# Three moves in the order of a two-layer trunk: squares, norm powers, final scalings

## The diff under test

Half of slab 1's squares (tiles 0 to 3) go beside slab 1's output products 4 to 6; the other four stay among slab 0's first four gates, and slab 1's sums follow each gate at once instead of two places later. In layer 1 the power for the next slab's norm goes to the first group of a slab's projections. Of slab 6's final scalings, numbers 2 and 3 go behind the last slab's last residual, and 4 to 7 behind its statistics; the last row is put into the other half of its buffer, so that it need not wait for these scalings.

```diff
-            more = {6: ("xrow", l, 1)} if n == 0 else {end - 46: ("xpow", l, n + 1), end - 43: ("xrow", l, n + 1)}
+            more = {6: ("xrow", l, 1)} if n == 0 else {0: ("xpow", l, n + 1), end - 43: ("xrow", l, n + 1)}
...
         put(i, ("gate", l, n, c))
         if n == 0:
-            put(i, ("hcast", l, 1, c), ("gsq", l, 1, c))
-            put(i + 2, ("gsum", l, 1, c))
+            if c < 4:
+                put(i, ("gsum", l, 1, c), ("hcast", l, 1, c), ("gsq", l, 1, c + 4))
+            else:
+                put(i, ("gsum", l, 1, c), ("hcast", l, 1, c))
...
-                    put(i + 7 + c2, ("final", l, n, c2))
+                    put(i + (10 + 3 * (c2 // 4) if n == NG - 2 and c2 > 1 else 7 + c2), ("final", l, n, c2))
...
             more += [("hcast", l, 0, k) for k in ((2 * c - 4, 2 * c - 3) if 2 <= c < 6 else ())]
+            more += {4: [("gsq", l, 1, 0), ("gsq", l, 1, 1)], 5: [("gsq", l, 1, 2)], 6: [("gsq", l, 1, 3)]}.get(c, [])
             out1.append((1.93, 1.0, [("out", l, 1, c)] + more))
...
                 elif kind == "frow":
-                    if s[2] > 0:
+                    if s[2] == NG - 1:
+                        ac.wait_ge(*C.at("dwide", "gate", 1, NG - 2, 7))
+                    elif s[2] > 0:
                         ac.wait_ge(*C.at("dwide", "final", 1, s[2] - 1, 7))
                     ac.wait_ge(*C.at("prow", *s))
-                    ac.act(RB[:, 1, :], PS[BANK[s]], AF.Copy).then_inc(*C.up("arow", *s))
+                    ac.act(RB[:, int(s[2] < NG - 1), :], PS[BANK[s]], AF.Copy).then_inc(*C.up("arow", *s))
...
-                    dv.stt(hc, hc, gfin[:, c:c + 1], RB[:, 1, :], ALU.mult, ALU.mult).then_inc(*C.up("dwide", *s))
+                    dv.stt(hc, hc, gfin[:, c:c + 1], RB[:, int(n < NG - 1), :], ALU.mult, ALU.mult).then_inc(*C.up("dwide", *s))
```

## The computation

```python
for i in range(2):                                    # two layers
    xn = rmsnorm(h, norm_mix[i])
    z = xn @ w_in[i]
    o_a = chunked_relpos_attention(...)               # 8 heads, band of 9 chunks of 64
    o_b = mla_attention(...)                          # 4 heads, latent keys, block-causal
    h = h + concat(o_a * silu(g_a), o_b * silu(g_b)) @ w_out[i]
    gate = sigmoid(rmsnorm(h, norm_ple[i]) @ w_pg[i] + b_pg[i])
    h = h + (p[i] @ w_pe[i]) * gate
return rmsnorm(h, norm_final)                         # (16, 2048, 1024) f32
```

## Baseline

| what | before |
|---|---|
| time, median of 3 runs | 2004.05 us (2003.12 to 2006.33) |
| the profiled execution's own time | 2004.15 us |
| its span on the slowest core (core 2) | 2002.6 us; all cores 1987.4 to 2002.6 |
| TensorE products busy | 1896.1 us, 95% |
| VectorE busy | 1255.6 us, 63% |
| ScalarE busy | 1225.6 us, 61% |
| GpSimd busy | 168.8 us, 8% |
| TensorE waiting for slab 1's first squares, layer 0 and layer 1 | 1.7 and 4.0 us; core 0 3.5 and 1.6, core 4 3.1 and 3.7, core 7 2.5 and 3.6 |
| TensorE waiting for the mask fills of GpSimd, whole span | 5.1 us, 5 times; 1.4, 1.4 and 0.7 us right behind powers in layer 1 |
| one power of 128 x 4 on GpSimd | 1.01 us |
| start of the fourth and the fifth gate product in layer 1 | 1747.79 and 1751.67 us |

### Profiler output for the unedited kernel

One profiled execution on the slowest core, in us unless ns is written; L12 is line 12 of the kernel. 1 busy time (PEld: TensorE's weight loads), 2 busy tenths in 40 slices (PEclk: granted clock), 3 DMA queues, 4 the chain that ended last, 5 costly groups with the idle time before them and its releaser, 6 DMA issues.

```text
span 2002.6 us, 36671 instructions; the slowest of 8 cores (1987.4 to 2002.6 us)
## 1 busy us (share of the span) xinstructions
PE 1896.1 (95%) x14267; PEld 1039.5 (52%) x14532; DVE 1255.6 (63%) x2725; ACT 1225.6 (61%) x2333; POOL 168.8 (8%) x416
## 2 busy tenths in 40 slices
PE   4899999999999999999999999999999999999996
PEld 2355565655556564444445555555555556555453
DVE  3676656457665545576776766654676655377868
ACT  2457485855748577666535466576555757676664
POOL 5000000000000000001020000000000000000000
PEclk9999999999999999999999999999999999999998
DMA  9532212122211194748842211121221209445523
GB/s 180 131 101 77 68 50 67 46 66 79 74 51 49 46 244 131 242 134 193 173 136 67 67 45 59 46 58 33 62 64 56 54 11 228 138 133 170 158 75 121
DMA packets 84790, 199.43 MB, mean 100 GB/s; under 512 B 9750, under 2 KB 26890, under 8 KB 82058
## 3 DMA queue, kind: packets, MB, share of 16 engines
q1 hardware_dynamic: 75050, 167.19, 26.1%
q0 software_dynamic: 9568, 29.89, 9.1%
HBM read 172.27 MB, written 52.03 MB: 112 GB/s over the span
## 4 chain that ended last, share of the span: by engine, by line
PE 78%; DVE 9%; ACT 5%; DMA 3%; issue 3%; POOL 1%; POOLq 0%; DVEq 0%; SPq 0%
PE psa L105 77%; ACT sb_pt L112 3%; PE psa L108 1%; DVE sb_sc L116 1%; DMA sb_w<-w_in 1%; ACT sb_sc L112 1%; DVE sb_hb L124 1%; DVE sb_pt L116 1%; DMA rows<-sb_rwo 1%; DVE sb_mx L124 1%; POOL sb_rwc L116 1%; DVE sb_qb L116 1%; DVE sb_qa L127 1%; DMA sb_ckt<-rows 1%; DMA sb_rb<-rows 1%
## 5 line engine op out<-in xcount | busy, mean ns | idle before, releaser
L112 ACT ACTIVATE sb_pt<-psa 128x512 bf16<-128x512 f32 (+3 forms) x1248 | 608.1, 557 | 85.4 <-PE psa L105 75.9
L105 PE MATMUL psa<-sb_hb,sb_w 128*128 128x512 bf16 x2490 | 602.1, 382 | 22.1 <-DVE sb_sg L124 7.0
L105 PEld LDWEIGHTS psa<-sb_hb,sb_w 128*128 128x128 bf16 x2560 | 243.0, 98 | 294.3 <-issue 12.9
L105 PE MATMUL psa<-sb_qb,sb_ckt 128*128 128x512 bf16 (+3 forms) x1224 | 322.5, 346 | 6.3 <-ACT sb_pt L112 1.5
L116 DVE TENSOR_TENSOR sb_pt<-sb_pt,sb_eb 128x256 bf16<-128x256 bf16 (+2 forms) x608 | 176.4, 295 | 138.5 <-ACT sb_pt L112 127.9
L105 PE MATMUL psa<-sb_w,sb_hb 128*128 128x512 bf16 x1011 | 237.3, 379 | 3.8 <-DVE sb_qa L127 1.1
L105 PE MATMUL psa<-sb_ckvt,sb_pt 128*128 128x129 bf16 x2176 | 224.1, 220 | 8.5 <-POOL sb_pt L133 5.1
L105 PEld LDWEIGHTS psa<-sb_ckvt,sb_pt 128*128 128x128 bf16 x2176 | 168.7, 98 | 99.5 <-POOL sb_pt L133 8.1
L105 PE MATMUL psa<-sb_qa,sb_ka 128*128 128x256 bf16 (+3 forms) x855 | 197.3, 296 | 4.6 <-ACT sb_pt L112 2.5
L105 PEld LDWEIGHTS psa<-sb_va,sb_pt 128*128 128x128 bf16 x2240 | 134.9, 98 | 89.8 <-DVE sb_pt L116 18.8
L112 ACT ACTIVATE sb_sc<-psa 128x512 f32<-128x512 f32 x161 | 96.1, 597 | 131.0 <-PE psa L105 126.0
(11 more groups left out here) (164 smaller groups left out, 2494.5 us busy)
## 6 DMA issues: line engine op xcount, KB each, us to landing
sb_xs<-x SPq DMA_DIRECT2D x72, 256.0 KB, 3.6
mixd<-sb_mx SPq DMA_DIRECT2D x128, 128.0 KB, 1.9
sb_xs<-h SPq DMA_DIRECT2D x56, 256.0 KB, 3.5
sb_w<-w_in POOLq DMA_DIRECT2D x24, 512.0 KB, 16.9
sb_rb<-rows SPq DMA_DIRECT2D x38, 256.0 KB, 3.6
sb_w<-mixd SPq DMA_DIRECT2D x8, 1024.0 KB, 9.0
sb_w<-x SPq DMA_DIRECT2D x16, 512.0 KB, 13.4
h<-sb_w SPq DMA_DIRECT2D x16, 512.0 KB, 6.6
```

The source lines that it names most:

```text
L105: return self.place(lambda h: h.matmul(out, lhsT=lhsT, rhs=rhs, start=start, stop=stop, skip_group_check=skip))
L112: return self.place(lambda h: h.activation(out=out, in_=in_, func=func, scale=scale))
```

## A guess before measuring

TensorE was taken to bound the kernel (95% busy), so only its waits and the tail behind its last product count. Terms of 4 + 1.8 + 2 + 1.3 = 9.1 us less gave 1995 us, range 1990.5 to 2000.5 us.

## Measured

About level: a run takes 0.39% less time than it did.

| what | before | after |
|---|---|---|
| time, median of 5 runs | 2003.12 us | 1994.39 us |
| ratio after to before | | 0.9961, 95% interval 0.9946 to 0.9976 |
| the profiled execution's own time | 2004.15 us | 1994.32 us |
| span of the slowest core; all cores | 2002.6 us (core 2); 1987.4 to 2002.6 | 1992.8 us (core 4); 1983.5 to 1992.8 |
| TensorE waiting for GpSimd's mask fills | 5.1 us, 5 times, longest 1.4 | 3.0 us, 6 times, longest 0.8 |

A forecast was written before the change was run, and what follows sets the result against it.

The forecast's parts named there:

- Layer 1, 4 us: Layer 1's gate stage: without the wait for slab 1's first sums and the slow products, fifth gate starts about 4 us earlier.
- The next wait: Layer 1's gate stage: TensorE next waits for the third embedding product's bank, reckoned at 1.1 us.
- Layer 0, 1.8 us: Layer 0's gate stage: the same wait, 1.72 us, goes, for about 1.8 us.
- with no slow products after it: Layer 0's gate stage: its 1.72 us wait is followed by no slow products, so about 1.8 us in all.
- Powers, 2 us: GpSimd: moving the 1.01 us norm power from ahead of the mask fills TensorE awaits saves about 2 us.
- The third: Last of three slabs where TensorE's wait for mask fills was to lose up to a power, within about 2 us.
- Tail, 1.3 us: End of kernel: with two final scalings ahead, the last statistics come at 1988.5 instead of 1989.81, 1.3 us.
- The rival: Gate and fill waits only move to banks and sums: 2001.5 us, no change; chance of within 0.2% given as 0.13.
- The slow products: Layer 1's gate stage: four products after the wait took 1.91 us, against 1.03 us before; counted within the 4 us.

## Looking back

### Why the prediction was right

**Main cause.** Most of the gain, 5.4 of 7.8 us by the ratios, is TensorE's wait for slab 1's first squares, which is gone. TensorE takes its instructions in order; the sums stood two gates behind, their squares stood on ScalarE behind the first tanh, and the tanh needs a norm row that lands 3.5 to 7.1 us after the first gate product. With the squares and sums moved alone the kernel ran at 0.9973 of the time before (0.9962 to 0.9984), and the gate stage (from slab 0's first gate product to slab 2's first output product) changed from "landing plus 14.88 us", and more where products ran slowly, to "18.04 us, or landing plus 12.27 us if that is more" on every core; the landing is the time from the same gate product to VectorE's first gate instruction, which needs the row. With the norm powers and the scalings moved alone it ran at 0.9991 (0.9981 to 1.0001), and what those two give is shown by the traces only.

**It is the order, not ScalarE's load.** With nothing changed but the sums one place later, all squares where they were, the stage was the landing plus 12.61 us (or 17.74 us, if that is more; 1.2 us longer in two of sixteen) and the ratio 0.9984 (0.9974 to 0.9994). By the traces it gained less because the later sums ran into slab 2's sums, which use the same bank, one of TensorE's output buffers (0.77 us in each layer). With only four squares early and the sums in their old place, the first wait was gone as well, but the fifth sum met its square for up to 1.16 us, and the ratio, on another chip, was 0.9982 (0.9971 to 0.9993). These intervals overlap; the order among the three is read from the stages.

**The terms one by one.** The prediction was 4 us for the wait and the slow products in layer 1's stage, 1.8 us for the wait in layer 0's, 2 us for the norm powers that hold up GpSimd's mask fills, 1.3 us for the tail from the last statistics to the end, together 9.1 us; measured 8.7 us by the medians (by the ratio, 0.9961 with an interval from 0.9946 to 0.9976, 7.8 us).
- Layer 1, 4 us: on the core of each neighbouring pair whose span is longer (cores 0, 2, 4, 7 before; 1, 3, 4, 6 after), which sets the time, the mean stage fell from 22.7 to 19.3 us, 3.4 us; on the other four from 18.8 to 18.0 us. On the slowest core the fifth gate product started 9.80 us after the first, for 14.16 us before, with landings of 6.97 and 7.10 us; some 4 us less was forecast. The next wait, said to be 1.1 us for the bank of the third embedding product, was 1.03 us there.
- Layer 0, 1.8 us: undersized. On the same cores the stage fell from 21.5 to 18.4 us, 3.1 us. The step that failed is "with no slow products after it", read from core 2 alone. There the wait was 1.72 us; on cores 0 and 7 it was 3.48 and 2.48 us, and slow products cost 1.6 us more on both. One core's timeline was taken for all eight, although waits of 2.5 to 3.5 us on cores 0, 4 and 7 had been read.
- Powers, 2 us: 1.7 us. Two slabs gave 0.93 and 0.79 us. The third, counted for up to a power, gave nothing: there the fill waits for the other power, of 1.64 us, and TensorE still waits 0.67 us.
- Tail, 1.3 us: 1.32 us, the same within 0.03 us on every core.

Summed for the cores that set the time this is 3.4 + 3.1 + 1.7 + 1.3 = 9.5 us. The start of the kernel up to VectorE's 300th instruction, which the change does not touch, varies by core from 209.2 to 216.0 us before and 209.9 to 216.4 us after, so a difference of 0.8 us (by the ratio 1.7 us) between sum and measurement says nothing. That 9.1 us came so close to 8.7 us is in part luck: layer 0 was 1.3 us too small, layer 1 and the powers together 0.9 us too large.

**The rival.** It said that the waits would only move to banks and sums, because VectorE and ScalarE start at the landing whatever TensorE has done. They do move: in six of sixteen stages after the change TensorE waits for the bank. But the move is to a place 2.6 us of TensorE's work further on, and a landing before 5.8 us is now hidden whole; the longest wait left is 1.48 us.

**The slow products.** Their share was in the sum as part of layer 1's 4 us, and the traces bear it out: before, five of sixteen stages were 1.6 to 2.7 us longer than the landing explains; after, none. With squares and sums put back beside the moved powers and scalings, a wait of 4.71 us was followed by 3.5 us at a granted clock of 0.50, the lower of TensorE's two levels, 1.2 GHz. The Trainium skill, "TensorE: Matmul & The Clock Gate", section "What's actually happening", says that the array's clock is gated to half when TensorE has been idle, and that activity releases it. The trace agrees in kind, with 0.50 behind that wait.

### What to carry to other kernels

When an in-order engine waits for a small helper step (here a sum of four short products), look at what its input is queued behind on the other engine: a step that does not need the late value must not stand behind one that does. Before pricing such a wait, read it on every core and write the stage as a function of the late event; "landing plus 14.9 us" with a floor said more than any one core's gap. Moving the waiting step back alone gave part of the gain and found the next shared bank; moving its input forward, for all the tiles, shortened the stage further (landing plus 12.27 us for 12.61 us) without that wait.

### What the hardware showed that I had not expected

**Which core's row is late.** In layer 1, in all eight traced kernels (this change, the kernel before and six variants), the core of each neighbouring pair (0 and 1, 2 and 3, 4 and 5, 6 and 7) with the longer span had the later landing: 32 of 32 pairs. After the change it was 6.32 for 2.88 us, 7.42 for 2.83, 6.97 for 3.06 and 7.42 for 3.19 us. Which of the two it is changes from run to run. It is also the core that reaches its first gate product later, counted from its own start (32 of 32). Holding slab 3's loads alone left the spread, and holding the embedding input too took 1.2 us off the mean but left 5.1 to 5.8 us on the later cores, where the same 280 KB took 6.59 us and on the neighbour 3.43 us. The Trainium skill, "HBM Reference", section "Specifications (TRN2)", says that the two cores of a pair share one memory's bandwidth. That would fit a trailing core whose row meets its neighbour's loads, but no run here held the neighbour's loads back, so it is not shown.

**The length of a wait alone does not decide the clock.** Before the change, waits of 2.48, 3.48, 3.56, 3.73 and 3.96 us were followed by slow products, at a granted clock of 0.50, and waits of 3.14 and 2.37 us were not; with the powers and scalings alone moved, one of 2.21 us was and one of 3.53 us was not.
